# Reordering a recurrence unit and spreading norms, turns and first loads in a two-layer trunk on eight cores

### Which function is being tuned?

```python
def rg_lru(x, w_r, b_r, w_i, b_i, lam):          # 8 heads of 64, width 512
    r = sigmoid(x @ w_r + b_r)                    # gate maps, per head
    i = sigmoid(x @ w_i + b_i)
    log_a = -8.0 * r * softplus(-lam)
    a = exp(log_a)
    b = sqrt(-expm1(2.0 * log_a)) * (i * x)
    return h                                      # h_t = a_t * h_(t-1) + b_t over positions

def even_mixer(h, ...):
    xa, ga, bg, cg, hs = split(h @ w_in, 5)       # each 512 wide
    xa = causal_dwconv(xa, conv_w) + conv_b       # 4 taps
    ya = rg_lru(xa, ...) * gelu(ga)
    yb = bg * causal_dwconv(cg * hs, sc_conv_w)   # 3 taps
    return concatenate([ya, yb]) @ w_out

for layer in (0, 1):                              # layer 0 even mixer, layer 1 odd mixer
    m = mixer(rms_norm(h, norm_mix_pre))          # odd: windowed pooling and a spatial gate
    h = h + rms_norm(m, norm_mix_post)
    n = rms_norm(h, norm_ffn_pre)
    f = (silu(n @ w_gate) * (n @ w_up)) @ w_down  # hidden width 2816
    h = h + rms_norm(f, norm_ffn_post)
```

### What does the change do?

In a unit of the even mixer, the exponentials, square root and scan of the last unit (`lru_tail`) now stand behind this unit's gate maps and tanh, where they stood in front of them. A PSUM bank is chosen as the one of its ring taken longest ago, and no longer by turns; in the output stage the gated products have three banks and the turns one. The second half's norms and the last output blocks of a stage are spread over more slots, with one norm block more between a norm and its turn. The first three groups of weights are put at three places of the start; the gate maps' weights, some constants, the mask and one gain are loaded later.

```diff
-ALONE = 8
+ALONE = 6
 
 VC_CONVW = 0
 VC_CONVB = 16
@@ -93,12 +93,14 @@
         self.steps = []
         self.n = {k: 0 for k in PE_SIGNALS + ACT_SIGNALS + DVE_SIGNALS + POOL_SIGNALS}
         self.bank_through = [()] * 8
+        self.bank_taken = [0] * 8
         self.tmp_through = [()] * NTMPALL
         self.tmp_freed = [0] * NTMPALL
         self.tmp_clock = 0
         self.tmpb_through = [()] * NTMPB
         self.tmpb_freed = [0] * NTMPB
-        self.turn = {"f": 0, "m": 0, "pair": 0, "tr": 0, "tmpb": 0, "hst": 0}
+        self.bank_clock = 0
+        self.next_slot = 0
         self.room = range(NTMP)
         self.banks = {}
         self.banks_for_mixing()
@@ -116,7 +118,7 @@
         self.stores = [0] * NHST
         self.gain = [None] * 4
         self.gain_xn = [0] * 4
-        self.weights_from = 0
+        self.weights_from = []
         self.build()
         self.place_weights()
 
@@ -137,7 +139,7 @@
 
     def banks_for_outputs(self):
 
-        self.banks = {"f": (0, 1), "m": (), "tr": (6, 7), "pair": (2, 4)}
+        self.banks = {"f": (0, 1, 2), "m": (), "tr": (7,), "pair": (3, 5)}
 
     def banks_for_mixer_and_outputs(self):
         self.banks = {"f": (), "m": (0, 1, 2, 3), "tr": (6, 7), "pair": (4,)}
@@ -146,17 +148,22 @@
         self.banks = {"f": (), "m": (0, 1, 2, 3, 4, 5), "tr": (6, 7), "pair": ()}
 
     def bank(self, ring, through):
-        k = self.banks[ring][self.turn[ring] % len(self.banks[ring])]
-        self.turn[ring] += 1
-        before, self.bank_through[k] = self.bank_through[k], through
-        return k, before
+
+        k = min(self.banks[ring], key=lambda k: self.bank_taken[k])
+        return k, self.take_banks(through, k)
 
     def pair(self, through):
-        k = self.banks["pair"][self.turn["pair"] % len(self.banks["pair"])]
-        self.turn["pair"] += 1
-        before = self.bank_through[k] + self.bank_through[k + 1]
-        self.bank_through[k] = self.bank_through[k + 1] = through
-        return k, before
+        k = min(self.banks["pair"], key=lambda k: max(self.bank_taken[k:k + 2]))
+        return k, self.take_banks(through, k, k + 1)
+
+    def take_banks(self, through, *banks):
+        before = ()
+        self.bank_clock += 1
+        for k in banks:
+            before += self.bank_through[k]
+            self.bank_through[k] = through
+            self.bank_taken[k] = self.bank_clock
+        return before
 
     def tmp(self, *through):
 
@@ -227,7 +234,7 @@
             assert ready <= self.first_use[u], (self.units[u], ready, self.first_use[u])
             after = max([self.last_pe[v] for v in under], default=0)
             cells[c:c + n] = [u] * n
-            wanted.append((max(ready, self.weights_from if i else 0), self.first_use[u], u, after))
+            wanted.append((max(ready, self.weights_from[min(i, 2)]), self.first_use[u], u, after))
         at = -1
         slots = {}
         for ready, first, u, after in sorted(wanted):
@@ -247,20 +254,22 @@
 
         self.banks_for_mixer_alone()
         norms = self.blocks([("n", 0, 0, b) for b in range(NB)], lag=2, ahead=3, gain=(PRE_MIX, 0), parts=SETUP_PARTS)
-        for _ in range(NB // 2 + 2):
+        for i in range(NB // 2 + 2):
+            if i == 2:
+                self.weights_from = [len(self.steps)]
+            if i == 4:
+                self.weights_from.append(len(self.steps))
             next(norms)
-        self.weights_from = len(self.steps)
+        self.weights_from.append(len(self.steps))
         self.room = range(NTMP, NTMPALL)
         units = self.even_units(0, [(j, t) for t in range(2) for j in range(4)])
         for i in range(4):
             for piece in units.pop(0):
                 piece()
                 next(norms, None)
-            if i == 0:
-                self.add("constants")
+            if i == 1:
                 self.set_gain(POST_MIX, 0)
                 self.set_gain(PRE_FFN, 0)
-                self.set_gain(POST_FFN, 0)
 
         self.room = range(NTMPALL - 10, NTMPALL)
         for piece in units.pop(0):
@@ -273,7 +282,6 @@
             pieces.pop(0)()
             pieces.pop(0)()
         self.banks_for_mixing()
-        self.add("mask")
 
 
         first = [(hc, 0) for hc in range(EARLY)]
@@ -287,22 +295,25 @@
         self.beside((0, 0), first, [(outs, 8, n - 8, n)], start=n - 8)
         self.banks_for_mixing()
         self.room = range(NTMP)
-        norms = self.blocks([("n", 0, 1, b) for b in range(NB)])
+        self.add("constants")
+        self.set_gain(POST_FFN, 0)
+        norms = self.blocks([("n", 0, 1, b) for b in range(NB)], lag=3)
         pieces = [p for unit in self.even_units(1, [(j, t) for j in range(4) for t in range(2)]) for p in unit]
-        self.beside((0, 0), second + rest, [(norms, NB + 3, 0, 14), (self.run(pieces), len(pieces), 14, 48)], stop=48)
+        self.beside((0, 0), second + rest, [(norms, NB + 4, 0, 18), (self.run(pieces), len(pieces), 18, 50)], stop=50)
         self.set_gain(PRE_MIX, 1)
-        left = self.beside_outputs((0, 0), second + rest, ("o", 0, 1), ("d", 0, 0), start=48)
+        left = self.beside_outputs((0, 0), second + rest, ("o", 0, 1), ("d", 0, 0), start=50)
         self.set_gain(POST_MIX, 1)
         self.set_gain(PRE_FFN, 1)
+        self.add("mask")
         every = [(hc, tile) for hc in range(HC) for tile in range(2)]
         for ffn, mixer, o, d in (((0, 1), 0, ("o", 1, 0), ("d", 0, 1)), ((1, 0), 1, ("o", 1, 1), ("d", 1, 0))):
             self.gated_units = {}
-            self.beside(ffn, every, [(left, 4, 0, 4), (self.odd(mixer), 4 * 7 + 2 * 16, 4, 70)], stop=70)
+            self.beside(ffn, every, [(left, 4, 0, 8), (self.odd(mixer), 4 * 7 + 2 * 16, 8, 70)], stop=70)
             left = self.beside_outputs(ffn, every, o, d, start=70)
             if d == ("d", 0, 1):
                 self.set_gain(POST_FFN, 1)
         self.gated_units = {}
-        self.beside((1, 1), every, [(left, 4, 0, 4)])
+        self.beside((1, 1), every, [(left, 4, 0, 8)])
         for _ in self.blocks([("d", 1, 1, b) for b in range(NB)]):
             pass
 
@@ -395,8 +406,8 @@
                     post=POST_MIX if what == "o" else POST_FFN, pre=PRE_FFN if what == "o" else PRE_MIX)
 
     def hload(self, it):
-        k = self.turn["hst"] % NHST
-        self.turn["hst"] += 1
+        k = self.next_slot % NHST
+        self.next_slot += 1
         it["slot"] = k
         before = self.tmp_through[2 * k] + self.tmp_through[2 * k + 1]
         self.loads[k] += 1
@@ -521,17 +532,14 @@
             pieces = []
             if l:
                 opens = i == 0 or order[i][0] != order[i - 1][0]
-                pieces += [p(self.lru_head, l, opens), p(self.sc_cg, c, opens), p(self.sc_hs, c)]
-            if old:
-                pieces.append(p(self.lru_tail, old))
-            if l:
-                pieces += [p(self.sc_out, c), p(self.lru_gates, l)]
+                pieces += [p(self.lru_head, l, opens), p(self.sc_cg, c, opens), p(self.sc_hs, c), p(self.sc_out, c),
+                           p(self.lru_gates, l)]
             if old:
                 pieces.append(p(self.lru_ga, old))
             if l:
                 pieces.append(p(self.add, "lru_gate", s=l))
             if old:
-                pieces.append(p(self.lru_out, old))
+                pieces += [p(self.lru_tail, old), p(self.lru_out, old)]
             units.append(pieces)
         return units
 
@@ -1175,7 +1183,6 @@
             pool.wait_ge("ident", 2)
             e.affine_select(out=IDENT[:], in_=IDENT[:], pattern=[[-1, P]], compare_op=ALU.not_equal, fill=1.0, base=0,
                             channel_multiplier=1).then_inc(sems["ident"], 1)
-            e.dma_start(out=WRI[:], in_=wri[:]).then_inc(sems["c_wri"], 16)
             ms = [0]
 
             def rstd(stat, ssq, width):
@@ -1208,6 +1215,8 @@
                     else:
                         dst, src = unit_view(u, D), w_dn[s.tag[1]][:, 2 * s.tag[2]:2 * s.tag[2] + 2, :]
                     e.dma_start(out=dst, in_=src).then_inc(sems[f"w{plan.sem[u][0]}"], 16)
+                elif k == "setup" and s.part == 2:
+                    e.dma_start(out=WRI[:], in_=wri[:]).then_inc(sems["c_wri"], 16)
                 elif k == "constants":
                     e.dma_start(out=SGW[:], in_=sgwT[:]).then_inc(sems["c_sgw"], 16)
                     e.dma_start(out=POOLW[:], in_=pool_w[:]).then_inc(sems["c_poolw"], 16)
```

### What did one profiled run look like?

The page is one execution under the profiler, slowest core; times in us unless marked ns, Lnnn a source line. Parts: engine busy times, 40 slices in busy tenths (PEclk is TensorE's granted clock), DMA queues, the critical chain, the costliest instruction groups (busy, mean ns, idle before and its releaser), DMA issues.

```text
span 1464.6 us, 18714 instructions; the slowest of 8 cores (1452.3 to 1464.6 us)
## 1 busy us (share of the span) xinstructions
PE 1337.5 (91%) x6448; PEld 610.4 (42%) x6448; DVE 593.5 (41%) x826; ACT 510.0 (35%) x773; POOL 216.6 (15%) x492
## 2 busy tenths in 40 slices
PE   2887897888989999999999998999999999999996
PEld 1333343433434444444444444444444444444443
DVE  3665443455546333542336233532346222212122
ACT  4655554457765232322115133322124111111110
POOL 3102012100002211201103113001112002000000
PEclk9899898999999999999999999999999999999999
DMA  8999448733446822983447824963456536954032
GB/s 189 205 168 187 95 111 190 156 66 58 73 86 201 190 92 101 178 146 65 82 92 210 177 88 118 175 110 58 87 128 187 134 113 144 173 101 85 1 115 87
DMA packets 50924, 183.88 MB, mean 126 GB/s; under 512 B 5904, under 2 KB 6032, under 8 KB 50576
## 3 DMA queue, kind: packets, MB, share of 16 engines
q0 software_dynamic: 28368, 102.38, 42.6%
q1 hardware_dynamic: 22320, 80.26, 16.3%
q10 hardware_dynamic: 144, 0.05, 0.0%
HBM read 251.48 MB, written 33.55 MB: 195 GB/s over the span
## 4 chain that ended last, share of the span: by engine, by line
PE 83%; ACT 6%; issue 4%; DMA 3%; DVE 3%; POOL 1%; ACTq 0%; SPq 0%; POOLq 0%; DVEq 0%
PE psum L787 39%; PE psum L852 21%; PE psum L796 11%; PE psum L840 7%; DMA WORK<-x 2%; PE psum L820 2%; PE psum L862 2%; ACT L926 1%; DVE WORKB L1039 1%; DMA wring<-w_sc 1%; DVE psum L1025 1%; DVE WORK L1029 1%; POOL STAT L1188 1%; ACT WORKB L910 0%; PE psum L804 0%
## 5 line engine op out<-in xcount | busy, mean ns | idle before, releaser
L787 PE MATMUL psum<-XN,wring 128*128 128x512 bf16 x2816 | 650.5, 386 | 27.0 <-DVE A L1045 14.6
L787 PEld LDWEIGHTS psum<-XN,wring 128*128 128x128 bf16 x2816 | 277.5, 99 | 365.5 <-issue 53.2
L852 PE MATMUL psum<-wring,A 128*128 128x512 bf16 x1408 | 307.3, 379 | 1.0 <-DVE A L1045 1.0
L1045 DVE TENSOR_TENSOR A<-A,psum 128x512 bf16<-128x512 bf16 x176 | 120.7, 686 | 323.7 <-PE psum L787 323.6
L900 ACT ACTIVATE A<-psum 128x512 bf16<-128x512 f32 x176 | 105.0, 597 | 390.9 <-PE psum L787 390.7
L796 PE MATMUL psum<-XN,wring 128*128 128x512 bf16 x896 | 222.9, 400 | 9.4 <-DMA wring<-w_sc 5.0
L852 PEld LDWEIGHTS psum<-wring,A 128*128 128x128 bf16 x1408 | 137.0, 98 | 163.4 <-issue 1.5
L1025 DVE SCALAR_TENSOR_TENSOR psum<-psum,STAT,GAIN 128x1024 f32<-128x1024 f32 x64 | 82.7, 1293 | 297.4 <-POOL STAT L1188 297.4
L881 ACT ACTIVATE WORKB<-psum 128x1024 bf16<-128x1024 f32 x64 | 65.5, 1024 | 344.0 <-PE psum L852 255.0
L796 PEld LDWEIGHTS psum<-XN,wring 128*128 128x128 bf16 x896 | 89.8, 102 | 122.5 <-issue 30.6
L840 PE MATMUL psum<-wring,Y 128*128 128x512 bf16 x512 | 117.8, 384 | 6.0 <-DVE WORK L1029 5.9
(11 more groups left out here) (113 smaller groups left out, 607.3 us busy)
## 6 DMA issues: line engine op xcount, KB each, us to landing
wring<-w_gu POOLq DMA_DIRECT2D x88, 512.0 KB, 13.9
hbuf<-WORK SPq DMA_DIRECT2D x48, 512.0 KB, 3.0
WORK<-hbuf SPq DMA_DIRECT2D x48, 512.0 KB, 4.2
wring<-w_dn POOLq DMA_DIRECT2D x44, 512.0 KB, 6.2
WORK<-x SPq DMA_DIRECT2D x32, 512.0 KB, 7.1
wring<-w_outs POOLq DMA_DIRECT2D x20, 512.0 KB, 5.1
wring<-w_sc POOLq DMA_DIRECT2D x12, 768.0 KB, 17.1
out<-WORK SPq DMA_DIRECT2D x16, 512.0 KB, 2.9
```

What stands on the lines that cost most here:

```text
L787: ins = e.matmul(ps(s.bank), lhsT=W[:, c, s.up * P:(s.up + 1) * P], rhs=XN[s.half][:, c, toks(s.tile)], start=(c == 0), stop=(c == KC - 1))
L852: ins = e.matmul(ps(it.pair + q), lhsT=A[:, c, blk(it.b)], rhs=W[:, c % 2, q * NT:(q + 1) * NT], start=(c == 0), stop=(c == HC - 1))
L1045: e.tensor_tensor(out=a, in0=a, in1=ps(s.bank), op=ALU.mult).then_inc(sems["up"], 1)
```

### How long did it take before?

| | before |
|---|---|
| device time of the profiled execution | 1466.38 us |
| span of its slowest core | 1464.6 us |
| TensorE (PE) busy | 1337.5 us, 91% |
| VectorE (DVE) busy | 593.5 us, 41% |
| ScalarE (ACT) busy | 510.0 us, 35% |
| GpSimd (POOL) busy | 216.6 us, 15% |
| mean granted TensorE clock, cores 0 to 7 | 0.966 to 0.974 |
| share of the chain that ended last | PE 83%, ACT 6%, issue 4%, DMA 3%, DVE 3%, POOL 1% |
| HBM traffic over the span | 195 GB/s |

### What was predicted before the run?

The prediction took TensorE, with gaps, to bound the kernel. Its terms, -12 - 8 - 6 - 4 + 5 = -25 us from about 1466 us, gave 1441 us, 8 times in 10 between 1428 and 1455 us.

### What happened to the run time?

Run time went up by 0.84%.

The changed kernel took 1478.09 us (median of 5 runs, fastest 1477.46) beside 1466.04 us for the kernel before (median of 5). The ratio is 1.0084, with a 95% interval of 1.0061 to 1.0107: slower by some 12 us. Some executions of both kernels took 1525 to 1699 us, those of the changed kernel with a lower granted clock on one die; the ratio leaves such runs out, the medians count them.

A forecast was written before the change was run, and what follows sets the result against it.

The forecast's parts named there:

- the unit's order: Even mixer units: tail moved back, copy follows only the convolution; 12 us gained in the first half, 8 in the second.
- the start: First loads: x no longer shares the DMA with early weights, second group asked for earlier; 6 us gained.
- the spread norms: Second half's norms: their wider spread takes half of the 8.0 us wait there, 4 us gained.
- the late constants and the single turn bank: 1.25 MB of constants and gain loaded where the DMA is 0.86 busy, one turn bank in output stages; 5 us lost.
- the gate maps' wait: TensorE waiting for ScalarE's bfloat16 copy of the convolved input: 19.4 us before 170 us, 17.1 after; to go almost wholly.
- The gate maps' early copy: Even mixer units: copy no longer behind the last unit's exponentials and square root, while TensorE does three projections; 12 and 8 us.
- The bound that the prediction set on this: First half's units: VectorE, busy 22.59 of 30 us, then sets the pace; the stretch shrinks by at most a quarter.
- The strongest counter-case: First half: DMA is the true pace, the wait turns to x or weights, late constants delay norms; about 1462 us.

### Why was the prediction right or wrong?

The forecast was 1441 us, 25 us faster; the kernel became 12 us slower. It was a sum of terms: 20 us from the unit's order, 6 from the start, 4 from the spread norms, less 5 for the late constants and the single turn bank. The largest had the wrong sign.

**The step that failed.** The prediction said that the tail (exponentials, square root, scan), once moved behind this unit's gate maps and tanh, would set the gate maps' wait of 36.5 us free, of which 20 us would reach the end. The main cause of the measured outcome is that move: with the old order put back alone, the changed kernel took 1445.25 us instead of 1478.09, and with the new order alone the kernel before took 1507.1 us instead of 1464.43. The order thus costs 31 to 43 us where it was to give 20. The prediction looked at what the copy no longer had to stand behind, and not at what now stands behind the tail. The gelu writes the buffer that the scan reads. Before, a copy, the wait for the gate maps, a table load and two tanh stood between square root and gelu, and the scan was made beside them. In the changed kernel the gelu follows the tail directly, ScalarE stands idle for 2.40 us in each of the first units, which run nearly alone, until the scan is done, and the next unit's copies, and with them its convolution, come behind. Such a unit takes 16.5 us where it took 13.9. The gate maps' wait itself, on which the term was built, did not go: it is 41.6 us in the changed kernel, and 41.5 us with the old order put back, though that kernel is 32.8 us faster. What shrank there is the wait of the output projection for the unit's product (15.1 to 2.8 us) and that for a bank which a gelu frees (6.7 us to nothing).

**How much of it is the gelu's wait.** ScalarE's idle time behind the scan at the gelu is 20.1 us in all, and with the gelu in a buffer of its own, order unchanged, the kernel took 1457.99 us, 20.1 us less. That both are equal to the tenth is chance, since not every wait of ScalarE reaches the end, but the size is shown. The other 12.7 us to the old order weren't taken apart, nor the 21.2 us to the kernel that kept the early copy and had the tail between it and the tanh (1436.81 us). That the product of a unit comes later, so that the output projection waits for it (15.1 us in the changed kernel, 11.2 with the own buffer, 2.8 with the old order), is seen in the traces and fits; it was not run by itself.

**The gate maps' early copy.** The idea was right in direction and too large. With the tail between the early copy and the tanh, the kernel took 1436.81 us, 7 to 8 us less than with the old order, where the prediction had 20. The prediction put 12 of the 20 in the first half's units; in the traces this run is ahead by 1.9 us at the eighth gelu there (189.53 against 191.43 us), and the rest comes later. The copy then waits for the convolution instead of for the exponentials (3.10 us at one of the units alone), and TensorE's wait for the copy is still 33 us, where it is 41.5 with the old order and was to go almost wholly. The bound that the prediction set on this, VectorE busy 22.59 of 30 us, was not what held: VectorE was busy less after the change (18.19 us), and so was ScalarE. A chain across two engines set the pace, not the load of either.

**The start.** Predicted 6 us; with the old order in the unit, putting the old first loads back cost 6 to 7 us (1451.42 against 1445.25 us). The size is right, and the second group of projections does start 6.5 us earlier with the new loads. The split was off: the wait for the second group's weights, which was to go, shrank from 6.9 to 4.5 us, and the four waits for the first norms from 21.4 to 17.9 us.

**The late constants and the single turn bank.** Predicted 5 us lost for both together. With the constants and the gain loaded early again the changed kernel took 1471.3 us instead of 1478.09, so 5 to 7 us for the constants alone, about as sized. The mechanism is only partly the one given: the load of x behind them took 25.93 us against 18.34 before, and still 23.25 us with the constants early. The single turn bank was not run by itself.

**The wider spread and the banks.** Predicted 4 us for the spread. All parts but the order gain 19.2 us together; the prediction's terms for them came to 5. Taking from the 19.2 the start's 6 to 7 us, and adding what the late constants cost, 5 to 7 us, some 17 to 20 us are left for the spread, the bank rings and whatever else is in the diff. This is a remainder, not a run of its own; it is the second term that the prediction missed, since it gave the new choice of banks nothing. Of the transposes' waits from 170 us on, the longest grew from 8.0 to 14.6 us, but the six others went, so that the sum stayed (14.3 and 14.6 us); with the constants loaded early it is 6.5 us between 220 and 330 us. What did shrink are the gated products' waits for the bank that VectorE's product of gate and up frees. In the kernel before:

```profile
PE psum L787 <- DVE A L1045: 14.6, 5, 3.1
```

In the changed kernel this row (L795 behind L1053) is 4.9 us, and with the old banks and the new order it is 11.9 us. Bank choice by age and a third bank may be behind that; no run shows it alone.

**The strongest counter-case** named was the DMA as the true pace of the first half. It was busy 1.03 of the time between 60 and 90 us in both kernels, but moved only 166 GB/s after where it had moved 187 before, and TensorE's waits there were for ScalarE's copy and not for a load. The kernel with the tail between copy and tanh got through the same units in 13.1 to 13.4 us each, with the DMA busy as much. So the DMA was not what held the units in the changed kernel.

### What carries over to other kernels?

When a step is moved in an in-order program, list what comes directly behind it at its new place, and which buffers those steps overwrite: here the moved scan held up a gelu that writes its input, and 20 us hung on that reuse. Work that another engine must finish needs something to do between it and its consumer; two tanh and a table load, 2.45 us, were just enough to hide a multiply and scan of 2.15 us, and with the early copy kept, the whole change lost 12 us with the tail behind the tanh and gained 27 us with the tail in front of them. The wait that one sets out to remove is no measure of the gain: here it was as long in the slow kernel as in the fast one. When all engines of a stage are busy less than before and the stage takes longer, look for a loop across engines, and take its length from one instruction to the same one a unit later.

### What did the runs show of the hardware?

The cost of idling TensorE is more than the idle time. In the stretch of units alone the granted clock fell from 0.89 to 0.77, and in the windows from one unit to the next 43 to 44 matmuls took 11.90 and 12.02 us after, 10.91 and 10.96 us before. Over the whole kernel the same 6448 matmuls took 1338.1 us with the new order and 1328.9 us with the old one put back, at mean granted clocks of 0.963 and 0.973, so that of the 32.6 us between these two spans 9.2 are slower matmuls and 23.4 idle time. Two units of the kernel before (columns as in the windows above):

```profile
62.86:76.71 13.85, 10.91 (x44) 4.54 (x43) 10.54 (x20) 9.67 (x13) 1.07 (x2) 0.88 1.03 197
76.71:90.61 13.90, 10.96 (x44) 4.55 (x43) 10.03 (x20) 9.66 (x13) 1.07 (x2) 0.88 1.04 167
```

The same two units of the changed kernel:

```profile
65.40:82.19 16.79, 11.90 (x43) 4.77 (x42) 9.85 (x19) 9.56 (x12) 1.06 (x2) 0.80 1.03 166
82.19:98.65 16.46, 12.02 (x43) 4.80 (x42) 9.83 (x19) 9.56 (x13) 1.05 (x2) 0.81 1.03 165
```

After its wait for the second group of weights, the kernel before started a matmul of 512 columns every 427 ns (8 of them from 36.14 us on, the first gap 379 ns); in a stretch without waits, from 129.4 us on, it started one every 216 ns. These are the two levels of the clock, 1.2 and 2.4 GHz (512 columns in 427 ns are 1.2 in one ns). The Trainium skill, "TensorE: Matmul & The Clock Gate", Part 1, has just these two levels with 426.7 and 215.7 ns from one matmul of 512 columns to the next; this trace agrees.

The number of table loads (ScalarE's change from one set of functions to another) did not change, 67 in both kernels, though tanh now stands directly in front of the exponentials: the five loads in front of tanh are gone, and the gelu's grew from 11 to 16. After a gelu and copies the next tanh needed no load, and the exponential right behind the tanh had one, so in these units tanh came with the gelu's set. The Trainium skill, "ScalarE: Activation LUTs", section "Table sets: the hidden batching unit", lists tanh in the set of exp and lets the pair share a load. In the changed kernel's first unit, with no gelu yet, the trace agrees: two tanh at 49.25 and 49.84 us and the exponential at 50.41 us have no load between them. In the other 15 units the pair did not share one. By these rows it counted which set the function before had left. The section "What ACT_TABLE_LOAD costs" gives 1283 ns and a drain, 2.66 us in all; the load took 1283 ns here too, but from the end of the tanh to the start of the exponential passed only 1.3 us (82.17 to 83.49 us), so the measured price of a switch is 1.3 us.
